# One block for the group norm and the first chunk's merge, norm and queries; modulation's last eight pieces inside the HGRN scan

### What does this kernel compute?

```python
D_MODEL = 1024; BRANCH_WIDTH = 512; N_BRANCH = 3      # 128 prompt + 512 sample tokens, one layer
def adaln(cvec, w, b):
    m = jax.nn.silu(cvec) @ w + b                     # w: 1024 x 6144
    return jnp.split(m[..., None, :], 6, axis=-1)     # sh1, sc1, g1, sh2, sc2, g2
def rwkv7_branch(pc, S0, lp, latent):
    ...
    y = (ys[0] + ys[1]).astype(jnp.float32)
    mu = jnp.mean(y, axis=-1, keepdims=True)
    var = jnp.mean(jnp.square(y - mu), axis=-1, keepdims=True)
    y = ((y - mu) * lax.rsqrt(var + RWKV_GN_EPS)).reshape(B, T, C_WIDTH) * lp['rw_ln_g'] + lp['rw_ln_b']
    bonus = jnp.sum(heads(r) * heads(k) * lp['rw_rk'], axis=-1, keepdims=True) * heads(v)
    return (y + bonus.reshape(B, T, C_WIDTH)) * g, jnp.stack(finals, axis=1)
def token_mixers(h, lp, S_a0, S_c0, latent):
    ...
    ga, gb, gc = jnp.split(jax.nn.sigmoid(pg), N_BRANCH, axis=-1)
    merged = ga * (ya @ wb[0]) + gb * (yb @ wb[1]) + gc * (yc @ wb[2])
    return merged @ lp['w_out'], S_a, S_c
def trunk_layer(x, mod, lp, S_a0, S_c0, latent):
    sh1, sc1, g1, sh2, sc2, g2 = mod
    h = rms_norm(x, lp['norm1']) * (1 + sc1) + sh1
    mix, S_a, S_c = token_mixers(h, lp, S_a0, S_c0, latent)
    x = x + g1 * mix
    h = rms_norm(x, lp['norm2']) * (1 + sc2) + sh2
    x = x + g2 * peer_ffn(h, lp)                      # peer_ffn: queries h @ p_wq, top-k, expert rows gathered
    return x, S_a, S_c
```

### What was edited?

Modulation's pieces 4 to 11 move out of the two RWKV blocks into the HGRN scan, one piece for each group, in halves of 1 MB through one buffer: one half's 32 matmuls at the third chunk of a group, the other's at the fifth, the transpose at the first chunk of the next group. The group norm and `merge_first` become one block. The group norm is cut by tokens first: unit 0 is the prompt chunk of all four channel tiles, units 1 to 4 are the other 512 tokens of one tile each and are placed between the matmuls of the merge and the queries. Branch products go in quads, branch by branch, the RWKV branch last. The y's of the other tokens are loaded at the end of the block. x sits in the buffer of hT, and PEER's `hs_` and `y_tok` get buffers of their own. The pieces of the diff that matter:

```diff
+class ModulationByHalves:
...
+        self.w = ctx.enter_context(nc.sbuf_tensor(name + "_w", [P, KD // 2, 4 * P], F32))
...
+    def load(self, sp, n):
+        if n >= 2 * len(self.chunks):
+            return
+        if n:
+            sp.wait_ge(self.used, n)
+        o = slice(KD // 2 * (n % 2), KD // 2 * (n % 2) + KD // 2)
+        sp.dma_start(self.w[:], self.A["w_ada"][self.chunks[n // 2]][:, o]).then_inc(self.w_in, 16)
+
+    def mm(self, pe, n):
+        pe.wait_ge(self.w_in, 16 * (n + 1))
+        if n % 2 == 0:
+            if n:
+                pe.wait_ge(self.mod_done, n // 2)
+            else:
+                pe.wait_ge(self.cleared, 1)
+        for k in range(KD // 2):
+            kk = KD // 2 * (n % 2) + k
+            for m in range(4):
+                last = self.nc.tensor.matmul(self.ps_r[32 * m:32 * m + 2], self.K.silu[:, 2 * kk:2 * kk + 2],
+                                             self.w[:, k, m * P:(m + 1) * P], start=(kk == 0), stop=(kk == KD - 1),
+                                             tile_position=(0, 32 * m))
+        last.then_inc(self.used, 1)
...
+    def turn(self, pe, i):
+        pe.wait_ge(self.row_taken, i + 1)
+        self.nc.tensor.transpose(self.ps_t, self.rows[:], self.K.ident).then_inc(self.turned, 1)
...
-ADA_START, ADA_CONV, ADA_KEYS = [0, 1, 2, 3], [4, 5, 6, 7], [8, 9, 10, 11]
+ADA_START, ADA_SCAN = [0, 1, 2, 3], [4, 5, 6, 7, 8, 9, 10, 11]
...
+        ada = ModulationByHalves(nc, ctx, K, A, "hg_ada", ADA_SCAN)
...
+                ada.load(sp, 0)
                 for g in range(8):
                     sp.wait_ge(st_ready, 4 * g + 1)
                     sp.dma_start(A["out_hgrn"][g], S[:, 0]).then_inc(st_out, 16)
+                    ada.load(sp, 2 * g + 1)
                     if 4 + g < HY_AHEAD:
                         hyena_load(4 + g)
+                    ada.load(sp, 2 * g + 2)
                 sp.wait_ge(st_out, 16 * 8)
...
+                    if g:
+                        ada.take(act, g - 1)
                 for n in range(18, 20):
                     take_hyena(n)
+                ada.take(act, 7)
...
                     hyena(4 + 2 * g + half, a, z)
+                    if n % NCH == 2:
+                        ada.mm(pe, 2 * g)
+                    elif n % NCH == 4:
+                        ada.mm(pe, 2 * g + 1)
+                    elif n % NCH == 0 and g:
+                        ada.turn(pe, g - 1)
                     pe.wait_ge(att_ready, n + 1)
...
+                ada.turn(pe, 7)
...
+                    if n % NCH == 1 and g:
+                        ada.add(dve, g - 1)
...
+                ada.add(dve, 7)
+                ada.gain(dve, 1, 4, "norm2")
...
-def rwkv_stage(nc, K, A):
+def rwkv_stage(nc, K, A, x3, h_tok, keys):
...
-            ada = Modulation(nc, c1, K, A, "rw_ada", ADA_KEYS, len(ADA_KEYS))
...
-                    for i in range(len(ADA_KEYS)):
-                        ada.mm(pe, i)
-                    ada.turn(pe)
...
-            ada = Modulation(nc, c1, K, A, "rw_ada1", ADA_CONV, 2, ps=ps_a)
...
+            def of(x, u):
+                return x[:, :, 0:LP] if u == 0 else x[:, u - 1, LP:T]
...
+                        if n < PAIRS:
+                            i = 3 * (2 * (n % 4)) + n // 4
+                            ins = sp.dma_start(wpair(n), A["w_branch"][i:i + 4:3].rearrange("a p k n -> p a k n"))
+                        elif n < PAIRS + KD:
+                            ins = sp.dma_start(w[:, n % RINGW], A["w_out"][n - PAIRS])
+                        else:
+                            ins = sp.dma_start(w[:, n % RINGW], A["p_wq"][n - PAIRS - KD])
+                        ins.then_inc(w_in[n % RINGW], 16)
+
+                    sp.dma_start(K.yT[0][:, :, 0:LP], A["y_scratch"][0][:, :, 0:LP]).then_inc(y_in[0], 16)
+                    weights(0)
+                    sp.dma_start(g2[:], A["rw_g2"]).then_inc(g2_in, 16)
+                    weights(1)
+                    sp.dma_start(sig[:], A["gate_scratch"][:, :, 0:P].rearrange("g p t -> p g t")).then_inc(sig_in, 16)
+                    weights(2)
+                    sp.dma_start(K.yT[1][:, :, 0:LP], A["y_scratch"][1][:, :, 0:LP]).then_inc(y_in[1], 16)
+                    for n in range(3, PAIRS + 2 * KD):
+                        weights(n)
+                        if n == RINGW + 1:
+                            sp.dma_start(x3[:], A["x"]).then_inc(x_in, 16)
+                    sp.dma_start(keys[:], A["p_keys"]).then_inc(keys_in, 16)
                     for b in range(2):
-                        sp.dma_start(K.yT[b][:], A["y_scratch"][b]).then_inc(y_in, 16)
-                    for i in range(len(ADA_CONV)):
-                        ada.load(sp, i)
-                    sp.wait_ge(y_in, 32)
+                        sp.dma_start(K.yT[b][:, :, LP:T], A["y_scratch"][b][:, :, LP:T]).then_inc(rest_in, 16)
+                    sp.wait_ge(keys_in, 16)
...
+                    mean(0)
+                    bonus(0)
+                    var(0)
+                    gmm(0)
+                    branch(0)
+                    branch(1)
+                    mean(1)
+                    branch(2)
+                    bonus(1)
+                    var(1)
+                    branch(3)
+                    gmm(1)
+                    branch(4)
+                    mean(2)
+                    branch(5)
+                    bonus(2)
+                    var(2)
+                    gmm(2)
+                    out(0)
+                    mean(3)
+                    bonus(3)
+                    out(1)
+                    var(3)
+                    gmm(3)
+                    total()
+                    mean(4)
+                    tokens()
+                    query(0)
+                    query(1)
+                    bonus(4)
+                    var(4)
+                    query(2)
+                    query(3)
+                    query(4)
+                    gmm(4)
+                    for hd in range(5, HEADS_P):
+                        query(hd)
...
+                    square(0)
+                    log(0)
+                    exp(0)
+                    for b in range(3):
+                        open_gates(b)
+                    for u in (1, 2):
+                        square(u)
+                        log(u)
+                        exp(u)
+                    out_squares(0)
+                    square(3)
+                    out_squares(1)
+                    log(3)
+                    act.wait_ge(sum_done, 1)
+                    rsqrt_log(K, rstd[:], ps[:, SUM, 0:P], 1.0 / D, "rms").then_inc(log_done, 1)
+                    act.wait_ge(log_done, 1)
+                    rsqrt_exp(K, rstd[:]).then_inc(root_done, 1)
+                    exp(3)
+                    for k in range(KD):
+                        act.wait_ge(scaled, k + 1)
+                        nc.scalar.activation(h[:, k], h[:, k], ACT.Identity,
+                                             bias=K.mod[:, 3 * KD + k, 0:1]).then_inc(shifted, 1)
+                    square(4)
+                    act.wait_ge(tok_mm, 1)
+                    nc.scalar.activation(h_tok[:].rearrange("p (a n) -> p a n", a=2), ps[:, TOK:TOK + 2], ACT.Copy)
+                    log(4)
+                    exp(4)
...
+                    keys_of(0)
+                    centre(0)
+                    add_bonus(0)
+                    nc.vector.tensor_scalar(K.half[:], K.mod[:, 2 * KD:3 * KD, 1], 0.5, None, ALU.mult)
+                    for u in range(1, UNITS):
+                        keys_of(u)
+                    finish(0)
+                    branch(0)
+                    branch(1)
+                    centre(1)
+                    branch(2)
+                    add_bonus(1)
+                    branch(3)
+                    finish(1)
+                    branch(4)
+                    centre(2)
+                    branch(5)
+                    add_bonus(2)
+                    finish(2)
+                    outputs(0)
+                    centre(3)
+                    add_bonus(3)
+                    outputs(1)
+                    dve.wait_ge(root_done, 1)
+                    for k in range(KD):
+                        nc.vector.scalar_tensor_tensor(out=h[:, k], in0=x3[:, k, 0:P], scalar=K.gain[:, 1, k, 0:1],
+                                                       in1=rstd[:], op0=ALU.mult, op1=ALU.mult).then_inc(scaled, 1)
+                    finish(3)
+                    centre(4)
+                    add_bonus(4)
+                    finish(4)
...
-def merge_first(nc, K, A, x3, h_tok, keys):
...
-        flat_h = K.hT[:].rearrange("p k t -> p (k t)")
-        hs_ = flat_h[:, 0:KD * LS].rearrange("p (k t) -> p k t", k=KD)
-        y_tok = flat_h[:, KD * LS:KD * LS + D]
+        hs_ = sb("hs", [P, KD, LS])
+        y_tok = sb("y_tok", [P, D])
...
-            rwkv_stage(nc, K, A)
+            x3 = K.hT
+            h_tok0 = c2.enter_context(nc.sbuf_tensor("h_tok0", [P, D], F32))
```

(123 more changed lines are left out.)

239 lines of the change are left out of this document (92 added, 147 removed).

### What did one profiled run look like?

The page is one execution under the profiler, slowest core; times in us unless marked ns, Lnnn a source line. Parts: engine busy times, 40 slices in busy tenths (PEclk is TensorE's granted clock), DMA queues, the critical chain, the costliest instruction groups (busy, mean ns, idle before and its releaser), DMA issues.

```text
span 3551.9 us, 43090 instructions
## 1 busy us (share of the span) xinstructions
PE 2894.5 (81%) x15848; PEld 1629.1 (46%) x15848; DVE 1863.2 (52%) x4035; ACT 740.9 (21%) x1542; POOL 815.0 (23%) x812
## 2 busy tenths in 40 slices
PE   6988888796999999968799967777777777777776
PEld 4746663474767666646333423333333333333333
DVE  1028866343334433233677567776666566654443
ACT  2113332003222212122122122122112211221122
POOL 0000000000100000000133443344444444453442
PEclk8998988897999999989899988888888898898888
DMA  4110010113111111165799899999999999999996
GB/s 193 54 39 15 21 52 26 71 54 122 31 31 41 31 31 32 34 242 205 307 370 377 349 363 362 373 369 393 368 381 384 387 377 379 384 381 382 387 389 268
DMA packets 136513, 803.80 MB, mean 226 GB/s; under 512 B 15415, under 2 KB 25399, under 8 KB 51736
## 3 DMA queue, kind: packets, MB, share of 16 engines
q0 software_dynamic: 92160, 671.13, 47.7%
q1 hardware_dynamic: 44184, 130.33, 10.7%
HBM read 787.51 MB, written 13.89 MB: 226 GB/s over the span
## 4 chain that ended last, share of the span: by engine, by line
DMA 20%; PE 13%; issue 7%; DVE 6%; POOL 5%; ACT 2%; POOLq 0%; DVEq 0%; ACTq 0%; SPq 0%; PEldq 0%
DMA pr_rows<-in_p_uv,pr_now 18%; PE pr_psy L2298 10%; POOL pr_rows L2193 5%; DVE pr_rows L2573 3%; PE pr_pss L2266 1%; DMA pr_w<-in_w_branch 1%; PE pr_pss L2252 1%; ACT pr_diag L2378 1%; PE pr_pss L2244 1%; DMA pr_mg<-gate_scratch 1%; ACT pr_act L2373 0%; DVE pr_weight L2583 0%; DVE pr_top_i L2492 0%; DVE pr_best_i L2492 0%; DVE pr_best L2489 0%
## 5 line engine op out<-in xcount | busy, mean ns | idle before, releaser
L2298 PE MATMUL pr_psy<-pr_rows,pr_diag 128*128 128x512 f32 x2432 | 1225.1, 663 | 398.6 <-ACT pr_diag L2378 395.8
L2298 PEld LDWEIGHTS pr_psy<-pr_rows,pr_diag 128*128 128x128 f32 x2432 | 505.5, 213 | 1108.9 <-issue 748.4
L2193 POOL DMA_INDIRECT pr_rows<-in_p_uv,pr_now x640 | 722.7, 1129 | 1078.6 <-PE pr_psy L2298 949.4
L2573 DVE CUSTOM_DVE_ANT_0 pr_rows<-pr_rows,h_tok 128x1024 f32<-128x1024 f32 x384 | 466.3, 1225 | 366.5 <-DMA pr_rows<-in_p_uv,pr_now 365.6
L2573 DVE CUSTOM_DVE_ANT_0 pr_rows<-pr_rows,pr_part 128x1024 f32<-128x1024 f32 x256 | 309.8, 1225 | 204.7 <-DMA pr_rows<-in_p_uv,pr_now 203.4
L1699 POOL TENSOR_TENSOR yT<-rw_sys,rw_bmask 128x128 f32<-128x128 f32 x40 | 18.2, 454 | 1401.6 <-DVE rw_sys L1798 1401.6
L2373 ACT ACTIVATE pr_act<-pr_dot 128x4 f32<-128x4 f32 x160 | 32.8, 205 | 1289.0 <-DVEq L2577 1288.9
L1443 PE MATMUL rw_gate_ps<-hT,rw_gate_w 128*128 128x320 f32 x768 | 265.6, 466 | 3.2 <-ACT rw_gate L1637 3.2
L2378 ACT ACTIVATE pr_diag<-con,pr_weight 128x128 f32<-128x128 f32 x640 | 204.5, 390 | 57.6 <-DVE pr_weight L2583 55.6
L1443 PEld LDWEIGHTS rw_gate_ps<-hT,rw_gate_w 128*128 128x128 f32 x768 | 130.5, 191 | 56.0 <-issue 15.4
L358 PE MATMUL hg_ps<-hT,hg_w 128*128 128x320 f32 x512 | 140.4, 438 | 13.6 <-DMA hg_w<-in_w_in 13.6
(11 more groups left out here) (420 smaller groups left out, 3366.1 us busy)
## 6 DMA issues: line engine op xcount, KB each, us to landing
rw_ada_w<-in_w_ada SPq DMA_DIRECT2D x8, 2048.0 KB, 12.6
rw_gate_w<-in_w_in SPq DMA_DIRECT2D x24, 512.0 KB, 4.1
pr_rows<-in_p_uv,pr_now POOLq DMA_INDIRECT x640, 10.1
st_ada_w<-in_w_ada SPq DMA_DIRECT2D x4, 2048.0 KB
hg_w<-in_w_in SPq DMA_DIRECT2D x16, 512.0 KB
rw_w<-in_w_in SPq DMA_DIRECT2D x15, 512.0 KB, 3.7
gate_scratch<-rw_gate SPq DMA_DIRECT2D x24, 320.0 KB, 4.2
mg_w<-in_w_branch SPq DMA_DIRECT2D x12, 512.0 KB, 10.2
```

Source lines behind the costliest of these rows:

```text
L2193: nc.gpsimd.indirect_dma_start(out=rows[:, r].rearrange("p u d -> p (u d)"), out_offset=None, in_=A["p_uv"], in_offset=bass.IndirectOffset ...
L2298: last = nc.tensor.matmul(ps_y[:, c % 2, a], diag[:, r], rows[:, r, 1, a * 512:(a + 1) * 512], start=(first and r == 0), stop=False, skip_ ...
L2573: nc.vector.tensor_tensor_reduce(out=rows[:, r, 0], in0=rows[:, r, 0], in1=h_tok[c % 2], scale=1.0, scalar=0.0, op0=ALU.mult, op1=ALU.add, ...
```

### What were the times without the change?

| | us |
|---|---|
| median of 3 executions | 3560.74 (3558.68 to 3572.14) |
| the profiled execution | 3553.68 |
| its span | 3551.9 |
| PE busy in the span | 2894.5 (81%) |
| DVE busy in the span | 1863.2 (52%) |
| block ahead of the RWKV scan, TensorE | 826.36 to 852.36 |
| group norm's block, TensorE | 1520.13 to 1569.28 |
| `merge_first`, from its first load to the first PEER matmul | 1570.60 to 1649.31 |

### What happened to the run time?

The kernel now needs 1.2% less time.

The changed kernel takes 3517.35 us (median of four, 3509.92 to 3526.73) against 3559.71 for the kernel before. The ratio is 0.9877, 95% interval 0.9852 to 0.9902, that is 35 to 53 us less. The profiled execution has a span of 3508.1 us against 3551.9, 43.8 us less.

What follows compares the result with a forecast made beforehand. Up to 1649 us, barrier-separated blocks were each taken as bound by their own chain, then expert-row gathers filling the DMA engines. Terms -11 - 45 + 14 = -42 us gave 3518 us, range 3498 to 3540.

Steps and rivals of the forecast that it cites:

- Step 1: Block ahead of the RWKV scan: without modulation's four pieces, its last TensorE work, it ends about 11 us earlier.
- Step 2: Group norm and merge, 129.2 us before, as one block: 83 to 86 us, a saving of about 45.
- the term put at nothing: Fused block: prompt tokens' group norm, estimated 13 us, hides behind the weight loads and the first two branches.
- Step 3: HGRN scan: modulation's eight pieces, 17 us with transposes, find few gaps on busy TensorE and cost 14 us.
- Step 4: Rest of the kernel: PEER's gathers are left alone, so what earlier blocks lose or win reaches the end whole.
- The way to no gain: HGRN scan: loads 2 to 3 us late add about 50 us, new block gains only 25; time near 3575 us.

### Why the prediction came true, and which of its terms did not

**The main cause.** The kernel got faster by 43.8 us in the profiled executions because PEER's first matmul came 46.4 us earlier, and 41.0 us of that lie between the start of the group norm and PEER: 129.2 us before, 88.2 after. Another 11.5 us come off the block ahead of the RWKV scan, and the HGRN scan pays 3.4 us for taking in modulation. The largest part is the order of tokens. With the same single block and the same loads, but the group norm of the 512 other tokens ahead of the merge as before, that stretch took 112.1 us, so 23.9 us come from letting the merge wait for the prompt chunk's group norm only. With the two blocks left as they were and only modulation moved it took 124.1 us; so 12.0 us come from the single block with its early weight loads and products in quads, and 5.1 us from taking modulation out of it. Of the 12.0 us the early loads are the larger part: TensorE's waits for the branch weights were 13.5 us with two blocks and 3.5 with one. The medians of the whole kernel agree in order and roughly in size: 10.4 us for moving modulation (with the other blocks' share in it), 8.4 for the single block, 24.2 for the order of tokens.

**Step 1, the block ahead of the RWKV scan ends 11 us earlier: right.** It went from 32.7 to 21.1 us. Modulation was the last thing TensorE did there, behind everything else, so its whole length came off.

**Step 2, group norm and merge in 83 to 86 us, 45 us less: the mechanism right, the size a little off.** It is 88.2 us and 41.0 less. The prediction took today's merge, 78.7 us, added some 8 us of matmuls and some waits for the group norm of the 512 other tokens (four units, one for each channel tile), partly in gaps, and let the prompt chunk's group norm hide whole behind the weight loads. Left out altogether the four units free 6.0 us, as it had them: in the stretch of the branch products, where the DMA share is 1.00, they cost 1.0 us for 6.1 us of work, later 3.8 us for 5.5. But the kernel without them still needs 82.2 us, 3.5 more than the old merge, though the group norm left in it was to hide whole: the term put at nothing is the shortfall. Of the 3.5 us, 2.0 lie ahead of the first output product (39.8 us from the block's first matmul, against 37.8 from the old merge's first load), and there the loads set the pace. The start alone is not it. The first branch product comes 9.4 us into the block, behind a wait of 3.9 us for the weights of RWKV's output gate; in two other kernels with the same block (they differ in the HGRN scan only) it came 6.7 and 6.9 us in, but TensorE then waited 5.1 and 4.9 us for branch weights instead of 1.6. From the group norm's first matmul to the first output product all three needed about the same time at nearly full DMA engines. The changed kernel, then those two:

```profile
1514.70:1556.70 42.00, 35.75 (x222) 28.48 (x223) 20.35 (x36) 16.45 (x18) 0.00 (x0) 0.92 0.96 333
```

```profile
1511.90:1555.40 43.50, 36.88 (x223) 29.37 (x224) 20.34 (x36) 16.47 (x18) 0.00 (x0) 0.88 0.93 321
```

```profile
1530.30:1573.30 43.00, 37.28 (x222) 29.03 (x223) 20.36 (x36) 16.47 (x18) 0.00 (x0) 0.85 0.94 325
```

That earlier loads would shorten this stretch is what these rows suggest; it was not tested.

**Step 3, the HGRN scan pays 14 of 17 us for modulation: wrong, it paid 3.4.** The step inferred from an average, TensorE busy 215.27 of 250 us, and so took little to find gaps. That row runs from 150 to 400 us, while the scan goes from 263.9 to 500.9: nearly half of it are projections ahead of the scan, with TensorE 89% busy. In the scan proper it is busy 197.38 of 237.00 us, 83%. And the idle time sits at fixed places of each group, and one half of each piece was put at one of them: the timeline of the kernel before shows, at the third and the fourth chunk, waits for VectorE of 1.40 and 1.27 us.

```profile
340.86 0.44 PE L583 MATMUL hg_pss<-hg_near,hg_i 64*128 64x64 f32 x4 [1.40 <-DVE hg_near L682]
...
346.07 0.44 PE L583 MATMUL hg_pss<-hg_near,hg_i 64*128 64x64 f32 x4 [1.27 <-DVE hg_near L682]
```

With modulation there the first of them is down to 0.43:

```profile
341.62 1.05 PE L208 MATMUL hg_ada_ps<-hg_ada_w,silu 128*2 128x128 f32 x32
343.12 0.44 PE L661 MATMUL hg_pss<-hg_near,hg_i 64*128 64x64 f32 x4 [0.43 <-DVE hg_near L762]
```

Over the scan those waits fell from 19.4 to 11.9 us, 7.5 us. TensorE's busy time rose by 208.3 - 197.4 = 10.9 us only, for 18.8 us of new work, 16.9 us of modulation's matmuls and 1.9 of its transposes, where 17 had been estimated. The scan's other matmuls took 5.7 us less, at a granted clock of 0.94 instead of 0.90, and the records of neighbouring matmuls overlap by 2.2 us more. Most of the 5.7 us is Hyena's projection, whose 256 matmuls in the scan took 77.12 us instead of 81.55 (third figure of the rows; kernel before, then after):

```profile
263.90:500.90 237.00, 81.55 (x256) 49.25 (x256) 6.99 (x16) 0.90 0.07 19
```

```profile
264.60:505.00 240.40, 77.12 (x256) 46.52 (x256) 7.00 (x16) 0.94 0.26 89
```

18.8 - 5.7 - 2.2 - 7.5 leaves 3.4, the growth that was measured. That the waits are what makes the place cheap was tested: 8.4 us more of the same matmuls at the fourth chunk, into the second of the waits, cost 1.0 us. At the first chunk, where neither engine waits for the other, they cost 11.2 us: VectorE's waits for that chunk's outputs rose by 8.6 us, and most of the rest is slower matmuls behind the wait between two groups.

The clock moves within each group. Each of the last seven groups begins behind a wait of TensorE of 2.89 us for VectorE. The first four matmuls of Hyena's projection behind it took 1.92 to 2.16 us in the kernel before (2.04 in the rows below), and 1.24 later in the same group. With modulation in the scan they took 1.94 us in the first of the seven, 1.68 in the second, which is shown, 1.41 in the third and 1.30 in the last four. Kernel before, then after:

```profile
323.05 2.04 PE L535 MATMUL hg_psy<-hT,hg_hy_w 128*128 128x320 f32 x4
...
334.36 1.24 PE L535 MATMUL hg_psy<-hT,hg_hy_w 128*128 128x320 f32 x4
```

```profile
324.54 1.68 PE L607 MATMUL hg_psy<-hT,hg_hy_w 128*128 128x320 f32 x4
```

The granted 0.90 is a mean of the two levels, 1.2 and 2.4 GHz; with modulation the upper one is back earlier. In the kernel before the clock fell to the lower level in each of the seven waits, or just behind it, and stayed there 6.8 us, 47.8 us in all; in the kernel after it stayed there 6.8 us once and 3.4 us six times, 27.3 us in all. One such stretch of each (the third figure from the end is the granted clock):

```profile
317.80:324.50 6.70, 4.89 (x38) 4.05 (x39) 4.99 (x9) 0.00 (x0) 0.00 (x0) 0.50 0.00 0
```

```profile
352.70:356.00 3.30, 3.30 (x36) 2.85 (x35) 2.94 (x5) 0.00 (x0) 0.00 (x0) 0.50 0.02 5
```

The Trainium skill, in "TensorE: Matmul & The Clock Gate", section "HAM oscillation — how this bites in real kernels", describes a loop whose waits for DMA, some 3 to 5 us between bursts of matmuls, throw TensorE back to its lower clock, so that each burst begins slow. The waits here are shorter, 2.89 us, and are for VectorE, but the trace of the kernel before agrees in all seven groups: 1.92 to 2.16 us behind the wait against 1.24. In the kernel after the clock still falls each time, but in the last four groups it is back before the same four matmuls, at 1.30 us.

**Step 4, the rest of the kernel leaves the gain alone: held as far as can be read.** PEER took 1902.6 us before and 1905.2 after; the same instructions took 1909.4 to 1917.6 us in five other kernels, so the 2.6 us say nothing.

**The sum.** Forecast was -11 - 45 + 14 = -42 us; measured -11.5 - 41.0 + 3.4 = -49.1, with +0.7 before the scan, -0.1 behind it, +2.1 in the RWKV scan and +2.6 in PEER back to -43.8. The total of 3518 us against 3517.35 is closer than its terms, and that is luck: the scan was charged 10.6 us too much, the fused block credited 4 us too much, and 5.3 us were lost in stretches that the sum did not hold. The way to no gain that was named, halves of the weights arriving late in the scan, did not happen: a half landed in 5.3 us, and TensorE had no wait for it.

### What carries over to other kernels?

A share of busy time does not price work that is added to a loop: look up, in one period of the timeline, where the engine waits and for whom, and put the work ahead of that wait; the same 8.4 us of matmuls cost 1.0 us ahead of such a wait and 11.2 us where neither engine had time to spare. And check that the window whose share is read is the loop, and not what stands ahead of it. Where a stage's first consumer needs only a part of the tokens, cut by tokens first and place the rest between the consumer's work: here that order was worth 23.9 us, the single block with early loads 12.0. And work taken out of a latency-bound block gives back less than its length: four pieces of modulation with their loads gave 4.4 us there, but 11.5 where they stood at the end, behind everything else.

### What was not expected of the hardware?

In two places the granted clock went with the amount of work. Without modulation the group norm's block ran at 0.72 instead of 0.84, and with it the HGRN scan ran at 0.94 instead of 0.90. But more work is not always better: with 8.4 us more at the first chunk the scan ran at 0.93, and the other matmuls took 2.4 us more. The traces show where. With the 8.4 us at the fourth chunk the lower clock lasted 3.4 us in each of the seven groups, 23.9 us in all. With them at the first chunk it lasted 3.4 and 6.8 us by turns, 34.1 us in all, and the four matmuls of Hyena's projection behind the wait took 1.30 to 1.41 us in one group and 2.19 to 2.36 in the next. Two of those stretches of that kernel, one after the other:

```profile
321.20:327.90 6.70, 5.51 (x39) 4.11 (x39) 4.37 (x8) 0.00 (x0) 0.00 (x0) 0.50 0.01 2
355.30:358.60 3.30, 3.04 (x34) 2.60 (x34) 3.20 (x7) 0.00 (x0) 0.00 (x0) 0.50 0.00 0
```

The wait ahead of them is 2.89 us each time. What decides between the shorter and the longer stretch stays open, and so does whether the added work itself raised the clock or only moved the groups in time.
